# A hybrid decoder layer on 8 cores: earlier constants and positions, fp32 affines between MLP tiles, logarithms moved in one attention group, decay logits on 32 rows a head

## The edit

It moves instructions and transfers, and lays out one small operand anew.

- The constants (identity and mask) are issued first on ScalarE's queue, and no longer behind x on SyncE's; the decay weights have their own semaphore, awaited before the decay logits.
- The positions of all groups are issued before the second group's x, no longer behind it.
- ScalarE's eight in-place fp32 affines of the first layer norm stand after relus 8 to 15 of the MLP's first half.
- In the second group (g = 1) the spreading of softmax sums, their logarithms and the scaling of the output move to other key tiles; the other groups keep their places.
- The decay logits take 32 rows a head (16 ranks, a row of ones, 15 zero rows), four heads on the 128 partitions, and are computed for two heads at a time.

```diff
-    ('BA', 8, 512), ('BQ', 8, 400), ...
+    ('BA', 8, 512), ('BQ', 8, 512), ...
+def sums_places(g):
+    return [((1, 2), (2, 2), 2), ((2, 5), (4, 6), -1), ((2, 4), (3, 5), 5), ((2, 4), (3, 5), 5)][g]
...
-            if kind == 'my' and c % 2 == 0:
-                T.ring(('z', g, c // 2), 'H', H)
+            if kind == 'my' and c % 4 == 0:
+                for h in (c // 2, c // 2 + 1):
+                    T.ring(('z', g, h), 'H', H)
...
-            pe.wait_ge(const_in, 32)
+            pe.wait_ge(const_in, 16)
...
-                proj(('alr', g), wq, 384, rb, m=16)
+                proj(('alr', g), wq, 384, rb)
...
-                    if p > 0 and i in ((1, 2) if g == 0 else (2, 4)):
-                        spread_sums(p - 1, int(i > (1 if g == 0 else 2)))
+                    if p > 0 and i in sums_places(g)[0]:
+                        spread_sums(p - 1, sums_places(g)[0].index(i))
...
-                    if c % 2 == 0:
-                        h = c // 2
-                        claim('z', g, h)
+                    if c % 4 == 0:
+                        pe.wait_ge(wa_in, 16)
                         pe.wait_ge(*T.done('alr', g))
-                        e.matmul(T[('z', g, h)], WA2[0:17, h * P:(h + 1) * P], A17[0:17, :], ...)
+                        for h in (c // 2, c // 2 + 1):
+                            claim('z', g, h)
+                        for h in (c // 2, c // 2 + 1):
+                            rows = slice(32 * h, 32 * h + 32)
+                            e.matmul(T[('z', g, h)], WA2[rows, :], A4[rows, :], ...)
...
+            e.dma_start(out=CST[:, :], in_=cst_d[:, :]).then_inc(const_in, 16)
             e.dma_start(out=PV[:, :], in_=pv_d[:, :]).then_inc(pv_in, 16)
...
-                    if p > 0 and i == (2 if g == 0 else 3):
-                        log_sum_of(g, 2 * p - 2)
-                    if p > 0 and i == (2 if g == 0 else 5):
-                        log_sum_of(g, 2 * p - 1)
+                    for hl in range(2):
+                        if p > 0 and i == sums_places(g)[1][hl]:
+                            log_sum_of(g, 2 * p - 2 + hl)
...
                 norm_by_halves(g, 1, lambda a, c: ln1_affine(g, a, c))
-                for c in range(8):
-                    act.wait_ge(h_ready, h_count(g, 1, c, 1))
-                    e.activation(R32[:, c, :], ...Identity, bias, scale...).then_inc(ln_out, 1)
                 for hf in range(2):
                     for j in range(16):
...
                         e.activation(TMP[:, j % 4, :], T[('f1', g, hf, j // 4, j % 4)], AF.Relu)...
+                        if hf == 0 and j >= 8:
+                            c = j - 8
+                            act.wait_ge(h_ready, h_count(g, 1, c, 1))
+                            e.activation(R32[:, c, :], ...Identity, bias, scale...).then_inc(ln_out, 1)
...
-            dve.wait_ge(const_in, 32)
+            dve.wait_ge(const_in, 16)
...
-                e.tensor_copy(A17[0:16, :], T[('alr', g)][0:16, :])...
+                e.tensor_scalar(A4[:, :], T[('alr', g)], pvc(PV_ONE), None, ALU.add)...
...
-                        if p > 0 and i == (2 if g == 0 else 5):
+                        if p > 0 and i == sums_places(g)[2]:
                             attention_out(g, p - 1)
+                        if p > 1 and i == 0 and sums_places(g)[2] < 0:
+                            attention_out(g, p - 2)
...
             fetch_x(0)
-            e.dma_start(out=CST[:, :], in_=cst_d[:, :]).then_inc(const_in, 16)
-            e.dma_start(out=WA2[:, :], in_=wa2_d[:, :]).then_inc(const_in, 16)
+            e.dma_start(out=WA2[:, :], in_=wa2_d[:, :]).then_inc(wa_in, 16)
...
+                if g == 0:
+                    fetch_positions()
                 if g + 1 < NG:
                     fetch_x(g + 1)
                     if g == 0:
                         keep_rope()
```

More of the change, by code:

```diff
@@ L101 @@
 PV_LNIN_G, PV_LNIN_B, PV_LN1_G, PV_LN1_B, PV_LN2_G, PV_LN2_B = 0, 8, 16, 24, 32, 40
-PV_BGATE, PV_GLAG, PV_QG, PV_KVG, PV_INVF = 48, 64, 72, 75, 77
+PV_BGATE, PV_GLAG, PV_QG, PV_KVG, PV_INVF, PV_ONE = 48, 64, 72, 75, 77, 78
 BLOCKS = [
[1 row of a table removed]
[1 row of a table added]
     ('WQB0', 3, 1024), ('WQB1', 3, 1024),
@@ L277, in build_program @@
     pv_d = nc.dram_tensor("pvec", [P, NPV], F32, kind="ExternalInput").ap()
-    wa2_d = nc.dram_tensor("wa2", [17, 512], F32, kind="ExternalInput").ap()
+    wa2_d = nc.dram_tensor("wa2", [P, 128], F32, kind="ExternalInput").ap()
     cst_d = nc.dram_tensor("cst", [P, 256], F32, kind="ExternalInput").ap()
@@ L306, in build_program @@
         PV = sb("PV", [P, NPV], F32)
-        WA2 = sb("WA2", [17, 512], F32)
-        A17 = sb("A17", [17, 512], F32)
+        WA2 = sb("WA2", [P, 128], F32)
+        A4 = sb("A4", [P, TG], F32)
         NBG = sb("NBG", [P, 16], F32)
@@ L323, in build_program @@
         w_in = [sem(f"weights_in{i}") for i in range(NSLOT)]
-        const_in, pv_in = sem("constants_in"), sem("parameters_in")
+        const_in, pv_in, wa_in = sem("constants_in"), sem("parameters_in"), sem("decay_weights_in")
         x_in = [sem(f"x_in{i}") for i in range(4)]
@@ L657, in pe_program @@
                     branch_tile('my', g, c)
-                    if c % 2 == 0:
-                        h = c // 2
-                        claim('z', g, h)
+                    if c % 4 == 0:
+                        pe.wait_ge(wa_in, 16)
                         pe.wait_ge(*T.done('alr', g))
-                        e.matmul(T[('z', g, h)], WA2[0:17, h * P:(h + 1) * P], A17[0:17, :], start=True, stop=True).then_inc(T.fills('z', g, h), 1)
+                        for h in (c // 2, c // 2 + 1):
+                            claim('z', g, h)
+                        for h in (c // 2, c // 2 + 1):
+                            rows = slice(32 * h, 32 * h + 32)
+                            e.matmul(T[('z', g, h)], WA2[rows, :], A4[rows, :], start=True, stop=True).then_inc(T.fills('z', g, h), 1)
                 for pair in range(2):
@@ L1017, in act_program @@
                 norm_by_halves(g, 1, lambda a, c: ln1_affine(g, a, c))
-                for c in range(8):
-                    act.wait_ge(h_ready, h_count(g, 1, c, 1))
-                    e.activation(R32[:, c, :], R32[:, c, :], AF.Identity, bias=pvc(PV_LN1_B + c), scale=pvc(PV_LN1_G + c)).then_inc(ln_out, 1)
                 for hf in range(2):
@@ L1026, in act_program @@
                         e.activation(TMP[:, j % 4, :], T[('f1', g, hf, j // 4, j % 4)], AF.Relu).then_inc(T.empties('f1', g, hf, j // 4, j % 4), 1)
+                        if hf == 0 and j >= 8:
+                            c = j - 8
+                            act.wait_ge(h_ready, h_count(g, 1, c, 1))
+                            e.activation(R32[:, c, :], R32[:, c, :], AF.Identity, bias=pvc(PV_LN1_B + c), scale=pvc(PV_LN1_G + c)).then_inc(ln_out, 1)
                     if hf == 0 and g + 1 < NG:
@@ L1274, in dve_program @@
             e.memset(Sbf[:, :, :], 0.0)
-            e.memset(A17[:, :], 1.0)
             e.memset(ELAST[:, :], 1.0)
@@ L1328, in dve_program @@
                 dve.wait_ge(*T.full('alr', g))
-                e.tensor_copy(A17[0:16, :], T[('alr', g)][0:16, :]).then_inc(T.empties('alr', g), 1)
+                e.tensor_scalar(A4[:, :], T[('alr', g)], pvc(PV_ONE), None, ALU.add).then_inc(T.empties('alr', g), 1)
                 for h in range(1, 8, 2):
@@ L1363, in dve_program @@
                 attention_sums(g, 3)
+                if sums_places(g)[2] < 0:
+                    attention_out(g, 2)
                 attention_out(g, 3)
@@ L1458, in fetch_x, with fetch_positions @@
                             e.dma_start(out=XF[:, 2 * q:2 * q + 2, :], in_=xt_d[2 * q * P:(2 * q + 2) * P, g * TG:(g + 1) * TG].rearrange("(a p) t -> p a t", p=P)).then_inc(xt_in, 16)
-            def keep_rope():
+            def fetch_positions():
                 sp.wait_ge(*T.done('kv', 0, 1, 3))
@@ L1465, in keep_rope @@
                     e.dma_start(out=POSB[32 * q:32 * q + 32, :], in_=pos_d[0:1, q * TG:(q + 1) * TG].partition_broadcast(32)).then_inc(pos_in, 16)
+            def keep_rope():
                 sp.wait_ge(sin_raw, 2)
@@ L1541, in prepare_shared @@
     mats['BA'] = np.concatenate([kr, kr, krs, krs, w_in[:, 3472:3728]], axis=1)
-    mats['BQ'] = np.concatenate([w_in[:, 3088:3472], w_in[:, 3072:3088]], axis=1)
+    mats['BQ'] = np.concatenate([w_in[:, 3088:3472]] + [w_in[:, 3072:3088], np.zeros((D, 16), np.float32)] * 4, axis=1)
     for hb in range(2):
@@ L1583, in prepare_shared @@
     pv[:, PV_INVF] = inv_freq[pidx % 32]
-    wa2 = np.concatenate([np.asarray(inp['w_gla_a2'][0], np.float32), np.asarray(inp['b_gla_a2'], np.float32).reshape(1, 512)], axis=0)
+    pv[16::32, PV_ONE] = 1.0
+    w_a2 = np.asarray(inp['w_gla_a2'][0], np.float32)
+    b_a2 = np.asarray(inp['b_gla_a2'], np.float32).reshape(1, 512)
```

(1 more changed line is left out.)

## The computation

```python
h = layer_norm(x, ln_in_g, ln_in_b)                       # (BATCH 8, SEQ 2048, D 1024)
q_g, k_g, v_g, r_g, a_lr, q_lat, kv_lat, gate_logits = split(h @ w_in)
# gated linear attention, 4 heads, dk 128, dv 256
log_a = log_sigmoid(a_lr @ w_gla_a2 + b_gla_a2) / 16      # a_lr has rank 16
o_gla = gla_chunked(q_g * 128 ** -0.5, k_g, v_g, log_a)   # S_t = diag(a_t) S_{t-1} + k_t^T v_t
y_gla = (rms_norm(o_gla) * silu(r_g)) @ w_o_gla
# latent attention, 8 heads, 128 + 64 rope, causal softmax
q = rms_norm(q_lat) @ w_q_b; kv = rms_norm(kv_lat[..., :256]) @ w_kv_b
q_rope, k_rope = apply_rope(...positions...)
y_mla = softmax_attention(q, kv) @ w_o_mla
g_gla, g_mla = split(sigmoid(gate_logits + b_gate))
h = layer_norm(2 ** 0.25 * h + (g_gla * y_gla + g_mla * y_mla) @ w_out, ln1_g, ln1_b)
h = layer_norm(2 ** 0.25 * h + square(relu(h @ w_ff1)) @ w_ff2, ln2_g, ln2_b)
```

## Where the time went without the edit

| | |
|---|---|
| time, 3 runs | 1534.61, 1554.58, 1680.14 us |
| profiled execution | 1538.42 us, span 1536.4 us, cores 1517.9 to 1536.4 us |
| busy: PE, ACT, DVE | 1372.1 us (89%), 803.0 us (52%), 748.9 us (49%) |
| mean granted TensorE clock of the slowest core | 0.970 |
| chain that ended last | PE 71%, ACT 10%, DVE 7%, issue 6%, DMA 5% |
| PE busy in 265 to 298 us, in 298 to 314 us | 26.88 us, 0.36 us |
| decay logits (L662), fp32 on 17 rows | 32 records for 16 tiles, median 640 ns |

### Profiler output for the unedited kernel

The page is one execution under the profiler, slowest core; times in us unless marked ns, Lnnn a source line. Parts: engine busy times, 40 slices in busy tenths (PEclk is TensorE's granted clock), DMA queues, the critical chain, the costliest instruction groups (busy, mean ns, idle before and its releaser), DMA issues.

```text
span 1536.4 us, 23096 instructions; the slowest of 8 cores (1517.9 to 1536.4 us)
## 1 busy us (share of the span) xinstructions
PE 1372.1 (89%) x7376; PEld 652.2 (42%) x7376; DVE 748.9 (49%) x1347; ACT 803.0 (52%) x1349; POOL 81.0 (5%) x156
## 2 busy tenths in 40 slices
PE   2869988689988998899998998989999999988996
PEld 1323446234433444544433344544443334436455
DVE  4743456436464355636264345563645334555234
ACT  2447576214455766713347677561445767657125
POOL 0000000000000000000000000000000000000000
PEclk9989999889998999999999999999999999999998
DMA  6535758958682756898792276699777216656781
GB/s 143 94 58 88 132 102 158 210 107 150 134 177 60 132 112 116 183 181 142 154 175 58 56 138 110 110 207 167 135 156 152 56 28 124 123 103 117 138 157 63
DMA packets 42469, 192.40 MB, mean 125 GB/s; under 512 B 4961, under 2 KB 7137, under 8 KB 25458
## 3 DMA queue, kind: packets, MB, share of 16 engines
q0 software_dynamic: 21888, 152.18, 56.8%
q1 hardware_dynamic: 20178, 38.45, 8.1%
q10 hardware_dynamic: 288, 0.30, 0.2%
HBM read 327.62 MB, written 15.47 MB: 223 GB/s over the span
## 4 chain that ended last, share of the span: by engine, by line
PE 71%; ACT 10%; DVE 7%; issue 6%; DMA 5%; DVEq 0%; SPq 0%; ACTq 0%; POOLq 0%
PE psb L432 48%; PE psb L644 4%; PE psb L681 4%; PE psb L594 3%; PE psb L455 2%; PE psb L598 2%; DMA ws<-wstream 2%; DMA TMP<-pos 2%; DMA WA<-wa 1%; ACT Sbf L893 1%; DVE Sst L1157 1%; ACT R L1020 1%; PE psb L607 1%; PE psb L622 1%; DVE xin L1109 1%
## 5 line engine op out<-in xcount | busy, mean ns | idle before, releaser
L432 PE MATMUL psb<-Rb,ws 128*128 128x512 bf16 x2096 | 489.9, 388 | 36.8 <-ACT TMP L1026 20.3
L432 PE MATMUL psb<-AR,ws 128*128 128x512 bf16 (+1 forms) x2432 | 470.2, 347 | 24.6 <-DVE R L1424 16.6
L432 PEld LDWEIGHTS psb<-AR,ws 128*128 128x128 bf16 x2432 | 235.6, 98 | 241.7 <-issue 42.7
L432 PEld LDWEIGHTS psb<-Rb,ws 128*128 128x128 bf16 x2096 | 204.0, 99 | 299.1 <-issue 81.5
L1026 ACT ACTIVATE TMP<-psb 128x512 f32<-128x512 f32 x128 | 74.0, 594 | 227.1 <-PE psb L432 207.5
L996 ACT ACTIVATE AR<-psb 128x1024 bf16<-128x1024 f32 (+1 forms) x144 | 139.0, 974 | 77.9 <-PE psb L598 75.9
L1443 POOL DMA_DIRECT2D ws<-wstream x152 | 80.8, 532 | 1411.6 <-PE psb L432 1273.3
L1407 DVE TENSOR_TENSOR AR<-TMP 128x512 bf16<-128x512 f32 x128 | 86.2, 688 | 100.6 <-ACT TMP L1026 100.4
L644 PE MATMUL psb<-AR,V 128*128 128x512 bf16 (+3 forms) x320 | 86.5, 362 | 33.7 <-DVE AR L1355 18.0
L923 ACT ACTIVATE AR<-R 128x256 bf16<-128x256 f32 (+1 forms) x104 | 48.0, 461 | 120.1 <-DVE R L1239 64.9
L594 PE MATMUL psb<-AR,KT 128*128 128x512 bf16 (+3 forms) x320 | 85.3, 357 | 4.2 <-DVE TMP L1344 4.1
(11 more groups left out here) (158 smaller groups left out, 1523.5 us busy)
## 6 DMA issues: line engine op xcount, KB each, us to landing
ws<-wstream POOLq DMA_DIRECT2D x132, 1024.0 KB, 9.8
ws<-wstream POOLq DMA_DIRECT2D x8, 768.0 KB, 10.3
xin<-x SPq DMA_DIRECT2D x12, 512.0 KB, 12.7
AR<-x_features SPq DMA_DIRECT2D x12, 512.0 KB, 22.8
h_spill<-AR SPq DMA_DIRECT2D x24, 256.0 KB, 23.0
out<-TMP SPq DMA_DIRECT2D x24, 256.0 KB, 3.5
R<-h_spill SPq DMA_DIRECT2D x24, 256.0 KB, 4.5
ws<-wstream POOLq DMA_DIRECT2D x8, 512.0 KB, 9.4
```

The source lines that it names most:

```text
L432: ins = e.matmul(T[key][0:m, 0:cols.stop - cols.start], wv[:, kc, col0:col0 + m], rhs[kc][:, cols], start=(kc == 0), stop=(kc == n - 1))
```

## Measured

Run time went up by 2.3%.

The kernel got slower: 1571.28 us median (1570.41 to 1578.58), and beside the kernel before on the same chips a ratio of 1.0233, with an interval of 1.019 to 1.0276: slower for certain, by some 2%. Forecast were 1490 us and a gain. Executions of one kernel can also fall into a disturbed state in which the cores of one die run at a lower clock; the ratios here leave those out, so they, and not medians that hold such runs, are what is compared.

A forecast was written before the change was run, and what follows sets the result against it. TensorE, busy 89% of the span, was taken to bound the kernel; 12 + 16.6 + 17 + 1 + 2 - 3 = about 46 us off the 1536.4 us span gave 1490 us, range 1477 to 1511.

The forecast's parts named there:

- The step that failed: Whole kernel: a TensorE wait that disappears, with nothing else ending at the same place, is worth its length; 17 us for affines.
- The second term that failed: Decay stage: a z tile holds a bank longer before the decay chain frees it; minus 3 us, lower TensorE clock included.
- The affines as such: MLP's first tiles: eight fp32 affines spread between later relus hide; 17 us of TensorE's 20.3 us wait over four groups go.
- The start: Start: constants go first, transposes end near 19 us instead of 33, late weights can hold back projections; 12 of 14 us.
- The positions: First group's MLP, second half: positions fetched before the long x transfers; all 16.6 us of TensorE's residual wait go.
- The decay logits in pairs: Decay logits: two heads side by side on separate rows might overlap, 2 us; banks held longer and lower clock, minus 3 us.
- the strongest adverse case: Gate stage: paired z tiles block banks, some 5 us a group; late starting weights cost 10 us; near 1520 us, chance 0.14.
- Attention: Second group's attention: of 18.0 us waited for masked tiles, only the changed placement of logarithms gains; 1 us.
- The clock: Whole kernel: a fuller TensorE may be granted a slightly lower clock; minus 3 us together with z tiles holding banks longer.

## Review

### Why the prediction was wrong

**The main cause.** Moving the fp32 affines out of the first relu's way took 5 us of wait from TensorE in each group, and with it a pause in the weight traffic. A weight block is requested when TensorE is done with an older one. With the pause, 11.0 us lay between two requests (640.99 to 652.02 us), and in that gap most of the 2 MB of x_features passed that stand ahead of the next group's third x tile on SyncE's queue; the tile landed 6.9 us after its issue. Without the pause 4.1 us lay between the requests, x_features and the tile had to share the DMA engines with large weight packets, and the tile took 31.9 us. VectorE, in order, stood before that tile's statistics, and TensorE waited for the squares of the MLP behind them: 57.9 us in three waits. With only the affines back in their old place that wait was 2.4 us and the kernel was 0.6% slower than the original, where the whole change was 2.3% slower. With only the affines moved in the original it became 1.3% slower, with three such waits of 52.2 us together. And with the whole change kept, but one weight transfer a group held until the tile had landed, the kernel took 1524.3 us and was 0.6% faster than the original. The last one shows that it was the order of requests, not the affines themselves and not a lack of bandwidth.

**The step that failed** is the rule that the forecast began with, that a wait of TensorE that disappears is worth its length "with nothing else ending at the same place", as it was used for the affines: 17 us of gain, nothing against it. The clause was written and not looked up. In the kernel before VectorE already waited for x's tiles, 9.1 us in four waits over the run, and the DMA engines were busy all the time in 265 to 298 us: a second deadline stood close behind the one removed. The transfer was an input that this step never priced; what the runs show in its place is the 57.9 us wait for the squares.

**The second term that failed** is the price of computing the decay logits for two heads at a time: 3 us together with the clock, where TensorE waited 21.1 us in four waits. With the logits one by one the time fell from 1571 to 1550 us.

**The affines as such** were judged rightly: forecast 17 us off TensorE's wait of 20.3, measured 19.1 (1.2 us left). But a three times longer wait came in its place.

**The start.** Forecast were 12 of 14 us, since the constants no longer come last; 2 us were set aside for late weights. The first projections began at 25.80 us instead of 35.86 us, 10.1 us earlier. The weights were not late (the projections waited 1.3 us, for VectorE). What was late is the last tile of x: VectorE began its statistics at 18.43 us, where it began them at 13.92 us in the original, and so the transposes ended near 24.5 us and not at the 19 us that I had set.

**The positions.** They are now fetched before the second group's x; forecast was that all 16.6 us of the wait for the residual go. With the two new waits removed, 5.7 us of it were left, so 10.9 us were gained; with the affines alone back, 12.2 us were left. Even with the positions there, VectorE's angle arithmetic stands behind the statistics of x's last tile (with the two new waits removed it began at 278.21 us, right behind them), which the chain had hidden behind the longer transfer. The term was right in kind and too large by a third.

**The decay logits in pairs.** Forecast 2 us of overlap and 3 us lost to banks and the clock; the strongest adverse case gave the banks 5 us in each group, and this happened: 21.1 us in four waits of up to 5.3. The pair holds two of the four banks of its ring until the second head's log decay is taken, and the next projection waits for the fourth head's. The overlap was real. A head alone took TensorE (kernel before; start us, us)

```profile
123.22 1.12 PE L662 MATMUL psb<-A,WA 17*128 17x512 f32 x2
```

and the pair as long as one head:

```profile
113.08 1.13 PE L673 MATMUL psb<-A,WA 32*128 32x512 f32 x4
```

That is 1.1 us saved in each of 8 pairs, 9 us of TensorE's time. It is not shown to have shortened the run: in this stage TensorE waits for ScalarE's gates as well (10.8 us in 5 waits), and without the pairing the kernel was faster.

**Attention.** Forecast was 1 us from other places for the softmax sums and logarithms in the second group. The wait for masked tiles went from 18.0 to 15.7 us, but that for ScalarE's exponentials of the same matmuls rose from 3.1 to 6.3 us, so that no gain is shown.

**The clock.** I feared that a fuller TensorE would be granted less. The runs show the opposite sign: 0.960 (median of cores 0 to 3) with the long waits, 0.976 before, 0.986 with both new waits removed. This is a mean over the whole run, stretches in which TensorE only waits included. The windows of the changed kernel show where it is lost (us, busy of PE, PEld, DVE, ACT and POOL, then clock, DMA share, GB/s):

```profile
655.00:660.00 5.00, 5.00 (x25) 2.29 (x24) 0.00 (x0) 3.74 (x6) 0.53 (x1) 1.00 0.99 175
660.00:665.00 5.00, 0.74 (x4) 0.13 (x2) 0.00 (x0) 0.00 (x0) 0.00 (x0) 0.86 1.03 205
665.00:670.00 5.00, 0.00 (x0) 0.00 (x0) 0.00 (x0) 0.00 (x0) 0.00 (x0) 0.50 1.00 167
...
680.00:685.00 5.00, 4.97 (x14) 1.73 (x14) 2.77 (x6) 0.42 (x2) 0.00 (x0) 0.59 0.01 3
685.00:690.00 5.00, 5.00 (x24) 2.25 (x23) 0.78 (x2) 0.00 (x0) 0.53 (x1) 1.00 0.20 26
```

After the long wait TensorE works at half the clock (1.2 of 2.4 GHz) for most of a slice: 14 matmuls in 680 to 685 us, where a full slice has 25. The eleven missing ones are 0.2 us each, and two or three of them are missing because the first still came one by one behind their squares: a long wait costs up to 2 us more than its own length.

**What would have been right.** With both new waits removed, by one held weight transfer a group and by logits one head at a time, the kernel took 1495.6 us, 5.6 us above the forecast of 1490. That is partly luck. Its three large waits are 11.8, 19.1 and 10.9 us shorter than before (start, relus, residual), less 4.4 us more for weights and 2.5 us for squares: some 35 us, where its span is 44.8 us shorter (1491.6 against 1536.4 us). The rest goes with a higher granted clock, 0.985 against 0.970 on the slowest core, which the forecast had as a cost. Of the two costs missing from the sum, one was not seen (57.9 us of wait) and one was seen, but set at 3 us together with the clock (21.1 us).

**Still open.** Whether x would also have come in time with larger packets, or with its last two tiles issued ahead of the 2 MB of x_features, was not tried. Nor is it known why on one core of eight x got through sooner with the same close requests, or why the last tile of x landed later at the start.

### What to carry to other kernels

Before a wait of the bottleneck engine is removed, look at what was being transferred during it, at what stands ahead on the same queue, and at which transfers the engine itself releases: a pause can be what spaces the requests. Where two queues share the DMA engines, order them with a wait on the issuing engine when one of them has a deadline; here one wait on GpSimd turned +2.3% into -0.6%. And count how long a tile holds its bank until the last engine has read it, not only how fast it is filled.

### What the hardware showed beyond what was expected

- Two queues with much work got equal numbers of packets (198 and 198 in 10 us, 164 and 166 in the 8 us before), so bytes went by packet size, 7.4 against 2.0 KB, and the queue of small packets had 14.7% of the engines' time.
- Two fp32 matmuls of 32 rows and 512 columns each, on different rows of the array and into different banks, took 1.13 us together, one alone 1.12 us.
- In one execution of the same program on eight cores, one core ended 24 to 32 us ahead of the other seven, with 27.6 us of wait for the squares where they had 53.7 to 59.1; its x tiles landed after 21.4 and 13.0 us in two groups, behind weight requests as close as on the others.
